# Channel vectors of the feed-forward stage loaded as rows and transposed, and gate banks released ahead of a wait

## The diff under test

Taps and bias of the feed-forward convolution, 176 columns of 128 channels, are no longer loaded with channels on partitions. They are loaded as 176 rows of 128 contiguous values into two tiles and turned by two TensorE transposes, and the real and imaginary S5 rates as 32 rows by a third. ScalarE copies the turned values out of the last PSUM bank. The S5 log steps are broadcast to all partitions and picked apart by two ScalarE copies. The tiles of turn 0 are issued ahead of the C matrices. In the branch stage the increments of `pg_free` come ahead of the wait for `gate_b`.

```diff
@@ -604,9 +604,9 @@
 
             @block.scalar
             def _(act):
-                act.wait_ge(sem("gate_b"), 48)
                 for j in two:
                     act.sem_inc(sem(f"pg_free{j}"), 1)
+                act.wait_ge(sem("gate_b"), 48)
 
                 def sigmoid_attended(n, j):
                     act.wait_ge(W.s("used", 0), n * 2 + j + 2)
@@ -1600,8 +1600,11 @@
         lay = Overlay(core, temps_at, 4 * 5 * D)
         V_raw = lay.take("v_raw", [P, G, D])
         UG, UV = lay.take("u_gate", [P, SEQ]), lay.take("u_val", [P, SEQ])
-        taps = lay.take("taps", [P, 3, 2 * FCH])
-        bias = lay.take("bias", [P, 2 * FCH])
+        conv = lay.take("conv", [P, 4, 2 * FCH])
+        taps, bias = conv[:, 0:3, :], conv[:, 3, :]
+        conv_rows = [lay.take(f"conv_rows{j}", [4 * FCH, P]) for j in two]
+        lam_rows = lay.take("lam_rows", [2 * S5_PAIRS, P])
+        log_step = lay.take("log_step", [P, 2 * S5_PAIRS])
         lay = Overlay(core, T.rest.at, T.rest.end - T.rest.at)
         stats = lay.take("stats", [P, 6, NB])
         count = lay.take("count", [P, P])
@@ -1631,21 +1634,23 @@
         place = lambda n: (n % 2, FCH + n // 2)
         steps = lambda b: slice(b * P, (b + 1) * P)
         LAST = NG - 1
+        small_bank = pD[:, 3, :]
         with nc.Block() as block:
 
             @block.sync
             def _(sp):
-                for j in range(3):
-                    sp.dma_start(taps[:, j, :], per_channel(io["ffn_conv_w"][0, j])).then_inc(sem("small"), 16)
-                sp.dma_start(bias[:, :], per_channel(io["ffn_conv_b"][0])).then_inc(sem("small"), 16)
+                for j in range(4):
+                    vector = io["ffn_conv_w"][0, j] if j < 3 else io["ffn_conv_b"][0]
+                    sp.dma_start(conv_rows[j // 2][j % 2 * 2 * FCH:(j % 2 + 1) * 2 * FCH, :], vector.rearrange("(k p) -> k p", p=P)).then_inc(sem("small"), 16)
+                S5.load_rows(sp, lam_rows, log_step)
                 def turn(i):
                     for j in range(G):
                         W.load(sp, 0, i * G + j, up[:, bass.ds((i * G + j) * P, P)])
                         W.load(sp, 1, i * G + j, up[:, bass.ds((i * G + j + FCH) * P, P)])
                         if j == 0:
                             V.load(sp, 0, i, down[bass.ds(i * (G * P), G * P), :])
+                turn(0)
                 S5.load_c(sp)
-                turn(0)
                 S5.load(sp)
                 with sp.Fori(1, NG) as i:
                     turn(i)
@@ -1723,6 +1728,14 @@
                     pe.wait_ge(sem(f"pu_free{slot}"), i * G + j + 1)
                     W.multiply(pe, slot, pU[slot], AH, AL)
 
+                def turn_rows():
+                    pe.wait_ge(sem("small"), 64)
+                    pe.wait_ge(sem("lam_rows"), 32)
+                    for j in range(2):
+                        pe.transpose(small_bank[:, j * 4 * FCH:(j + 1) * 4 * FCH], conv_rows[j][:, :], core.ident[0:4 * FCH, 0:4 * FCH])
+                    pe.transpose(small_bank[:, 8 * FCH:8 * FCH + 2 * S5_PAIRS], lam_rows[:, :],
+                                 core.ident[0:2 * S5_PAIRS, 0:2 * S5_PAIRS]).then_inc(sem("rows_turned"), 1)
+
                 def output_open(i):
                     V.wait(pe, 0, i)
                     pe.wait_ge(sem("f_low"), i * G + G)
@@ -1751,6 +1764,7 @@
                     project(i, 1, 1)
 
                 project(0, 0, 0)
+                turn_rows()
                 project(0, 0, 1)
                 S5.on_pe(pe, pC)
                 project(0, 1, 0)
@@ -1809,7 +1823,10 @@
 
             @block.scalar
             def _(act):
-                act.wait_ge(sem("small"), 64)
+                act.wait_ge(sem("rows_turned"), 1)
+                act.activation(conv[:, :, :], small_bank[:, 0:8 * FCH].rearrange("p (j k) -> p j k", j=4), ACT.Copy).then_inc(sem("conv"), 1)
+                S5.take_rows(act, small_bank[:, 8 * FCH:8 * FCH + 2 * S5_PAIRS], log_step)
+                act.wait_ge(sem("conv"), 1)
 
                 def group(i, more):
                     for j in range(G):
@@ -3482,15 +3499,24 @@
 
     def load(self, sp):
         io, sem, T = self.core.io, self.sem, self.T
-        two = lambda name: io[name][0].rearrange("(q r) p -> r p q", r=2)
-        for r in range(2):
-            half = slice(r * S5_P, (r + 1) * S5_P)
-            sp.dma_start(T.lam[half, 0, :], two("s5_lambda_re_2")[r]).then_inc(sem("lam"), 16)
-            sp.dma_start(T.lam[half, 1, :], two("s5_lambda_im_2")[r]).then_inc(sem("lam"), 16)
-            sp.dma_start(T.lam[half, 2, :], io["s5_log_step_2"][0].rearrange("(q r) -> r q", r=2)[r].partition_broadcast(S5_P)).then_inc(sem("lam"), 16)
         for i, name in enumerate(("s5_b_re_2", "s5_b_im_2")):
             for r in range(2):
                 sp.dma_start(T.B[r * S5_P:(r + 1) * S5_P, i, :, :], io[name][0].rearrange("(q r) p h -> r p q h", r=2)[r]).then_inc(sem("b"), 16)
+
+    def load_rows(self, sp, rows, log_step):
+        io, sem = self.core.io, self.sem
+        for i, name in enumerate(("s5_lambda_re_2", "s5_lambda_im_2")):
+            sp.dma_start(rows[i * S5_PAIRS:(i + 1) * S5_PAIRS, :], io[name][0].rearrange("(q r) p -> q (r p)", r=2)).then_inc(sem("lam_rows"), 16)
+        sp.dma_start(log_step[:, :], io["s5_log_step_2"][0].partition_broadcast(P)).then_inc(sem("log_step"), 16)
+
+    def take_rows(self, act, turned, log_step):
+        sem, T = self.sem, self.T
+        act.activation(T.lam[:, 0:2, :], turned.rearrange("p (i q) -> p i q", i=2), ACT.Copy).then_inc(sem("lam"), 1)
+        act.wait_ge(sem("log_step"), 16)
+        for r in range(2):
+            half = slice(r * S5_P, (r + 1) * S5_P)
+            src = log_step[half, :].rearrange("p (q r) -> p q r", r=2)[:, :, r]
+            act.activation(T.lam[half, 2, :], src, ACT.Copy).then_inc(sem("lam"), 1)
 
     def load_c(self, sp):
         io, sem, T = self.core.io, self.sem, self.T
@@ -3507,7 +3533,7 @@
 
     def on_act_step(self, act):
         sem, v = self.sem, self.T.v
-        act.wait_ge(sem("lam"), 96)
+        act.wait_ge(sem("lam"), 3)
         act.activation(v[:, 0, :], self.T.lam[:, 2, :], ACT.Exp).then_inc(sem("step"), 1)
 
     def on_act_powers(self, act):
@@ -3536,7 +3562,7 @@
         c1, c2, c3 = two_pi_parts()
         dve.memset(T.half_pi[:, :], np.pi / 2)
         done(dve.tensor_tensor_scan(count[:, :], self.core.ones[:, :], self.core.ones[:, :], -1.0, ALU.mult, ALU.add))
-        dve.wait_ge(sem("lam"), 96)
+        dve.wait_ge(sem("lam"), 3)
         lr, li = v[:, 1, :], lam[:, 1, :]
         done(dve.tensor_scalar(lr, lam[:, 0, :], -1e-4, None, ALU.min))
         dve.wait_ge(sem("step"), 1)
```

## The computation

```python
def first_block(...):
    ...
    g = jax.nn.sigmoid(gates.reshape(bsz, s_len, N_BRANCH, D_MODEL) + gate_b[l])
    m = (g[:, :, 0] * (y_rnn @ w_br_rnn[l])
         + g[:, :, 1] * (y_diff @ w_br_diff[l])
         + g[:, :, 2] * (y_fox @ w_br_fox[l]))
    x = x + m @ w_out[l]

    h = rmsnorm(x, norm2_g[l])
    u = causal_dwconv(h @ ffn_up[l], ffn_conv_w[l], ffn_conv_b[l])
    u_gate, u_val = jnp.split(u, 2, axis=-1)
    x = x + (jax.nn.gelu(u_gate) * u_val) @ ffn_down[l]
    return rmsnorm(x, final_g)

def s5_mixer(u, gate, lam_re, lam_im, log_step, b_re, b_im, c_re, c_im, ...):
    ...
    lr = jnp.minimum(lam_re.astype(jnp.float32), -S5_MIN_NEG)
    li = lam_im.astype(jnp.float32)
    step = jnp.exp(log_step.astype(jnp.float32))[:, None]
    mag = jnp.exp(lr * step)
    ang = li * step
    ...
```

## Baseline

| | us |
|---|---|
| median of 3 runs | 3317.57 |
| time of the profiled execution | 3314.21 |
| its span | 3312.5 |
| TensorE matmul busy | 3107.9 (94%) |
| VectorE / ScalarE / GpSimd busy | 1421.3 / 1119.7 / 752.8 |
| branch stage: first load issued / first matmul | 664.56 / 668.13 |
| feed-forward stage: first load issued / first matmul | 1422.25 / 1422.90 |
| feed-forward stage: first product taken out of PSUM by ScalarE | 1438.77 |
| issue of the S5 rates and B matrices by the sync queue | 1441.02 to 1472.09 |

### Its profile

The page is one execution under the profiler, slowest core; times in us unless marked ns, Lnnn a source line. Parts: engine busy times, 40 slices in busy tenths (PEclk is TensorE's granted clock), DMA queues, the critical chain, the costliest instruction groups (busy, mean ns, idle before and its releaser), DMA issues. The chain is left out here.

```text
span 3312.5 us, 39772 instructions
## 1 busy us (share of the span) xinstructions
PE 3107.9 (94%) x15115; PEld 2540.2 (77%) x15115; DVE 1421.3 (43%) x2254; ACT 1119.7 (34%) x1462; POOL 752.8 (23%) x482
## 2 busy tenths in 40 slices
PE   8998899999999999989999999988798999999988
PEld 6676777777877788868888888767777888878766
DVE  4355223411135513334444433473433656555666
ACT  4344234412146612223222222242332545324333
POOL 2000100012221122212124312201522333123333
PEclk9999999999999999989999999988799999899979
DMA  3110211032222122241111111124033110322223
GB/s 130 41 33 7 53 43 30 1 63 60 65 52 52 54 64 77 95 75 45 38 44 61 46 38 44 57 82 71 9 99 101 46 39 26 108 41 70 81 78 121
DMA packets 275519, 194.10 MB, mean 59 GB/s; under 512 B 66616, under 2 KB 246968, under 8 KB 275392
## 3 DMA queue, kind: packets, MB, share of 16 engines
q1 hardware_dynamic: 273280, 191.33, 20.4%
q10 hardware_dynamic: 2112, 1.05, 0.1%
HBM read 165.77 MB, written 26.57 MB: 58 GB/s over the span
## 5 line engine op out<-in xcount | busy, mean ns | idle before, releaser
L138 POOL TENSOR_TENSOR w_low<-w_raw,w_high 128x1024 fp32r<-128x1024 f32 (+1 forms) x180 | 416.2, 2312 | 1803.3 <-ACT w_high L131 1800.1
L156 PE MATMUL ffn_banks<-act_high,w_high 128*128 128x512 f32 x704 | 276.7, 393 | 12.3 <-POOL w_low L138 8.3
L131 ACT ACTIVATE w_high<-w_raw 128x1024 fp32r<-128x1024 f32 (+1 forms) x180 | 179.4, 997 | 313.4 <-PE mix_banks L156 173.5
L156 PE MATMUL ffn_banks<-act_low,w_high 128*128 128x512 f32 x704 | 276.2, 392 | 0.0
L156 PE MATMUL ffn_banks<-act_high,w_low 128*128 128x512 f32 x704 | 275.7, 392 | 0.0
L156 PE MATMUL mix_banks<-act_high,w_high 128*128 128x512 f32 x640 | 254.0, 397 | 10.2 <-ACTq L609 5.9
L156 PE MATMUL mix_banks<-act_low,w_high 128*128 128x512 f32 x640 | 250.0, 391 | 0.0
L156 PE MATMUL mix_banks<-act_high,w_low 128*128 128x512 f32 x640 | 249.7, 390 | 0.0
L156 PEld LDWEIGHTS ffn_banks<-act_high,w_high 128*128 128x128 f32 x704 | 133.4, 190 | 41.4 <-POOL w_low L138 8.9
L1736 PE MATMUL ffn_banks<-v_high,f_high 128*128 128x512 f32 x352 | 142.3, 404 | 15.2 <-issue 8.3
L156 PEld LDWEIGHTS ffn_banks<-act_high,w_low 128*128 128x128 f32 x704 | 133.6, 190 | 28.1
(11 more groups left out here) (640 smaller groups left out, 7245.4 us busy)
## 6 DMA issues: line engine op xcount, KB each, us to landing
w_raw<-in_w_in SPq DMA_DIRECT2D x106, 512.0 KB, 4.1
w_raw<-in_ffn_up SPq DMA_DIRECT2D x44, 512.0 KB, 3.9
w_raw<-in_w_out SPq DMA_DIRECT2D x24, 512.0 KB, 4.0
v_raw<-in_ffn_down SPq DMA_DIRECT2D x11, 1024.0 KB, 5.0
decay<-acum_rows SPq DMA_DIRECT2D x16, 512.0 KB, 3.8
x_ring<-in_x SPq DMA_DIRECT2D x8, 512.0 KB, 10.1
m_part<-gate SPq DMA_DIRECT2D x8, 512.0 KB
other<-m_part SPq DMA_DIRECT2D x8, 512.0 KB, 3.7
```

Source lines behind the costliest of these rows:

```text
L131: act.activation(self.high[slot][:, 0:nk, :], self.raw[slot][:, 0:nk, :], ACT.Copy).then_inc(self.s("high", slot), 1)
L138: pool.tensor_tensor(self.low[slot][:, 0:nk, :], self.raw[slot][:, 0:nk, :], self.high[slot][:, 0:nk, :].bitcast(F32), ALU.subtract).then_ ...
L156: last = pe.matmul(out[:, h, :] if not halves else out[h], w[slot][:, k, :], x[:, k, cols], start=(n == 0), stop=(n == 3 * nk - 1))
```

## Expected

TensorE, busy for 94% of the span, was taken to bound the kernel, so only its idle time counts. The terms, 2.4 + 8.3 + 3.5 - 0.7 - 0.8 = 12.7 us, gave 3305 us, range 3299 to 3312.

## Timing with the edit

Change in run time: -0.35%.

| | before | changed |
|---|---|---|
| median of 7 runs, us | 3316.83 | 3305.34 |
| lowest and highest | 3313.91 to 3317.7 | 3301.36 to 3307.27 |
| ratio, with 95% interval | | 0.9965 (0.9955 to 0.9976) |

A forecast was written before the change was run, and what follows sets the result against it.

The forecast's parts named there:

- both waits for a low part: Feed-forward stage: TensorE's two waits for a low part of a weight tile, 4.7 and 3.6 us, should vanish: minus 8.3.
- the second wait, at the start of turn 1: Feed-forward stage: 3.6 us, its late tile issued behind the S5 rates and B, on the sync queue from 1441 to 1472.
- the tiles of turn 0 must come ahead of C: Feed-forward stage: small vectors go as rows, tiles of turn 0 come next, expected by about 1435; first wait 4.7 us.
- Half clock behind the waits: Feed-forward stage: granted clock 0.50 and 0.62 for about 4 us after each wait comes back: minus 3.5 us.
- Gate banks given ahead of the wait for the gate biases: Start of the branch stage: of TensorE's 5.9 us wait about 2.9 us comes off at most; 2.4 taken.
- Three transposes more on TensorE: Feed-forward stage: three small transposes added on TensorE cost 0.7 us with their wait.
- S5 arithmetic on VectorE: Feed-forward stage, turn 1: the arithmetic on VectorE meets the first product sooner, costing 0.8 us.
- The way to the other side: Feed-forward transposes: TensorE stands for a late row load, stalls stay, 8 us added: 3325 us; slower by over 0.2%: 0.03.

## Afterwards

### Why the prediction was right, and where it wasn't

The forecast was 3305 us, and 3305.34 was measured. That the two agree to 0.3 us is luck: the forecast took 12.7 us off a median of three runs, 3317.57, and the measured gain is 11.5 us off a median of seven, 3316.83. The main cause is shown: taps and bias of the feed-forward convolution, loaded one number at a time, held the sync queue for 11.4 us at the head of the stage, and as rows for 1.5, so that the weight tiles behind them in the queue came in time and 8.3 us of TensorE's waiting went, with the half clock behind it. With only taps and bias as rows, beside the earlier release of the gate banks, the kernel took 0.9968 of before (0.9957 to 0.998), and the whole change 0.9965 (0.9955 to 0.9976). By stages the gain is 8.6 us in the feed-forward loop (716.26 us before, 707.69 after, from TensorE's first product of the stage to the issue of the loads behind the loop) and 3.1 us in the branch stage. What follows goes through the forecast step by step; a turn is one pass of the feed-forward loop, and C, B and the rates are parameters of the S5 mixer that the same queue loads.

- **That both waits for a low part vanish, 8.3 us:** right. The list of waits has none of them left.
- **That the second wait, at the start of turn 1, came from the S5 rates and B, on the queue from 1441 to 1472:** too narrow, and the step that failed, though the sum didn't. With the rates put back as columns and taps and bias as rows the wait didn't return (0.9968); with taps and bias put back and the rates as rows it didn't either. What counts is all that is issued ahead of turn 1's tiles, whichever load it is. Before, these left 49.6 us after TensorE's start in the stage; with 35 to 36 us, by the rows of taps and bias, and with 28.5 us, by the rows of the rates and the new order, TensorE has no such wait. The 18.9 us of the whole change (30.7 sooner, where the forecast had some 20) are more than is needed.
- **That the tiles of turn 0 must come ahead of C:** not needed. With this order alone, in the kernel before, the ratio was 1.0 (0.999 to 1.0009): the first wait went, and 2.5 us came at the transposes of C and 1.7 more at turn 1. With C ahead, and rows of taps and bias, nothing was lost.
- **Half clock behind the waits, 3.5 us:** about right. The loop lost 8.57 us; less the waits (8.3 gone, 3.0 new) and with 0.4 for the transposes, 3.7 are left for it by subtraction.
- **Gate banks given ahead of the wait for the gate biases, 2.4 us:** 2.7 at the wait, 3.1 to 3.7 over the branch stage. Given alone they made 0.9987 (0.9977 to 0.9996).
- **Three transposes more on TensorE, 0.7 us:** 0.42.
- **S5 arithmetic on VectorE, 0.8 us:** mis-sized, 3.0. What it misses is that the arithmetic would meet GpSimd: one operation took 2.43 us instead of 0.31 beside GpSimd's subtraction. Put into an idle stretch of VectorE it was 0.31 again, the 3.0 us wait fell away, and the loop took 704.23 us instead of 707.69. Without the 2.12 us of the stretch some 0.9 us would be left, by estimate, close to the 0.8.
- **The way to the other side, TensorE standing at the transposes:** it didn't happen, since the rows were there long before. With taps and bias as columns ahead of the rates' rows it did, 3.5 us, and the feed-forward part gained next to nothing (0.9988, with the gate banks in it). So the risk was real; it stayed away in the kernels where taps and bias went as rows.

VectorE's term cost 2.2 us more than I gave it. The gate banks (by 0.3 to 1.3) and the clock (by 0.2) gave more, and the transposes (by 0.3) took less, so that most of it cancels, which no step of the forecast provides for: 12.7 us forecast by the sum, 11.5 measured.

Not settled: whether the 3.5 us more that the changed kernel took between the first store of `x_mid` and the first of the S5 inputs belong to it. The kernel with the arithmetic moved has them too (65.52 us), the other six, the kernel before among them, have 61.7 to 62.1, and two of these are faster than before by as much as the whole change (0.9968 both). Part of it is the clock behind a 2.63 us wait: over the next 4 us it was 0.58 in the changed kernel and 1.00 in the kernel before. Nor is it shown that taps and bias are the only vectors whose rows would do: with the rates as rows and taps and bias as columns no wait for a low part came back either, only the 3.5 us at the transpose of the rates, which may cover a first wait, and a kernel with that transpose at a later place was not run.

### What to carry to other kernels

A queue that issues in order is a schedule of its own: add up what stands ahead of the load that is waited for, and shorten the sum, since a new order alone only moved the wait here (8.3 us became 7.8). A vector that goes onto partitions one number at a time costs the queue microseconds that no engine's busy time shows; loaded as rows of 128 contiguous values and transposed, the same vectors and the rates cost 0.42 us of TensorE here, where their rows were the first that the queue issued, and 3.5 us more where the rates' rows stood behind 11.5 us of columns. Where the last wait falls, look at once which engine meets which: here VectorE's small work came to stand beside GpSimd.

### What the runs showed of the hardware

- Four loads of 22 KB, channels on partitions, took 11.4 us to issue and 8.4 (taps) and 8.8 us (bias) each to land, at 5 to 9 GB/s with the DMA engines 79% busy over that stretch (1422.2 to 1438); as rows all four took 1.5 us to issue. The Trainium skill ("DMA: Bandwidth & Descriptors", "Rules for kernel authors") says that a non-contiguous last dimension becomes one descriptor for each element; the 28,404 packets less agree.
- How long a load holds the queue depends on what stands ahead of it. The six column loads of the S5 rates and log steps held it for 19.6 us directly behind the tiles of turn 0 in the kernel before, 17.5 there with taps and bias as rows, and 13.5 behind C, in both kernels with that order. So a sum of issue times, taken from another order, is an estimate.
- An operation of VectorE on 128x144 numbers took 2.43 or 2.44 us in place of 0.31 in each of the four kernels in which it began during a subtraction of GpSimd (the changed one, and those with rates as columns, with taps and bias as columns, and with taps and bias alone as rows), and 0.31 in those where it didn't. The same shows in the first 12 products of the two halves (gate and value) in the changed kernel's loop: VectorE's multiplication, both inputs in SBUF, begins during a subtraction of GpSimd and ends 1.07 to 1.09 us after the subtraction does, so that its own time varies with what is left of it, 1.77 us where 0.69 were left and 1.62 where 0.54 were:

```profile
1720.61 1.62 DVE L1945 TENSOR_TENSOR u_val<-u_val,u_gate 128x1024 f32<-128x1024 f32 x1
```

```profile
1718.74 2.41 POOL L138 TENSOR_TENSOR w_low<-w_raw,w_high 128x1024 fp32r<-128x1024 f32 x1 [30.29 <-ACT w_high L131]
```

- The same wait doesn't always cost clock. Behind the 3.0 us wait in turn 1 the granted clock held 1.00 in the changed kernel and with rows of taps alone, and fell to 0.77 over the next 15 us with the rates as columns behind the new order, where these instructions and waits were the same. The Trainium skill ("TensorE: Matmul & The Clock Gate", "What's actually happening") says that the number of matmuls at the slow clock at the start of a kernel varies from run to run (6, 11 or 14 in one kernel). What is seen here is of that kind, but behind a wait, and between kernels; whether the clock differs between runs of one kernel no trace here shows. Of the two kernels with the rates as columns, the one in which the clock held took 707.09 us for the loop and the other 710.11, with the same waits, so a difference of 3 us between two single traces proves little.
